# Two mixer layers and a gated attention block on eight cores: chunk ownership, first taps, own rows and unit order

## The edit

It does eight things. The first tap of each channel block goes to ACT. `LATE_GROUP` goes from 12 to 10, so that the eight chunks of the pool gate's set are multiplied on DVE; the `late` steps of the plan come two at a time. Sets are also turned between the two blocks of the PE taps. The own rows of h are computed on DVE from own rows of x and of the norm's factor (`own_h`), without the selection matmuls. The own units `br` and `rg` stand further forward in the plan: `rg` 2 in the attention, `rg` 3 ahead of the first retention scores. The four turns of h stand in a row, with four buffers, and the four mixes behind them. PE gets matmuls that nothing reads, five among the first modulation chunks and two behind the statistics of the second norm. The openings of the last slots are counted from `psb` 1 instead of `rg` 3.

```diff
-CONV_STEPS = [2 * (CONV_W - n + 1) for n in PE_TAPS]
+CONV_STEPS = [2 * (CONV_W - n) for n in PE_TAPS]
...
-    items = [("sk", 0), ("pick_h",), ("late", 2), ("split", 2), ("sv", 0), ("late_sum", 3), ("sq", 0), ("late_turn", 9), ("sq", 1), ("scores", 0), ("late", 3)]
-    fill = [("br", 0), ("br", 1), ("br", 2), ("br", 3), ("rg", 0), ("rg", 1)]
+    items = [("sk", 0), ("pick_h",), ("late", 2), ("own_h",), ("sv", 0), ("late_sum", 3), ("sq", 0), ("late_turn", 8), ("split", 2), ("sq", 1), ("br", 0), ("scores", 0), ("late", 2)]
+    fill = [("br", 1), ("br", 2), ("br", 3), ("rg", 0), ("rg", 1), ("rg", 2)]
     for g in range(GROUPS - 1):
...
+        items += [("split", 2 * g + 3), ("late", 2), ("sk", g + 1), ("late", 2), ("after", g), fill[2 * g], ("attend", g)]
+        items += [("split", 2 * g + 4), ("late", 2), ("sv", g + 1), fill[2 * g + 1], ("late_sum", 4 + g), ("scores", g + 1), ("late_turn", 9 + g)]
+        items += [("late", 2)] if g < 2 else []
...
-    items += [("split", 10), ("rk", 1), ("rq", 1), ("ret_scores", 0), ("split", 11), ("rk", 2), ("psb", 0), ("rg", 2), ("ret_scores", 1)]
-    items += [("rk", 3), ("psb", 1), ("rg", 3), ("ret_scores", 2), ("turn_h", 0), ("ret_scores", 3), ("turn_h", 1), ("mix_h", 0), ("turn_h", 2),
-              ("mix_h", 1), ("turn_h", 3), ("mix_h", 2), ("mix_h", 3)]
+    items += [("split", 10), ("rk", 1), ("rq", 1), ("rg", 3), ("ret_scores", 0), ("split", 11), ("rk", 2), ("psb", 0), ("ret_scores", 1)]
+    items += [("rk", 3), ("psb", 1), ("ret_scores", 2), ("turn_h", 0), ("ret_scores", 3)] + [("turn_h", q) for q in range(1, 4)]
+    items += [("mix_h", q) for q in range(4)]
...
-LATE_GROUP = N_MOD_GROUPS // 2
+LATE_GROUP = 10
...
+            def unread(n):
+
+                for _ in range(n):
+                    nc.tensor.matmul(ps[:, 1, 1, 0:TILE_W], mean_m[:, :], x_sb[:, 0, 0:TILE_W], start=True, stop=True, skip_group_check=True)
...
                     last.then_inc(pe_taps_done, 1)
+                    if m == 0 and mod_at[1] < set_of(LATE_GROUP) and mod_at[0] == MOD_CHUNKS * sum(MOD_SETS[mod_at[1]]):
+                        mod_turn(mod_at[1])
+                        mod_at[1] += 1
...
+                if i == 0:
+                    for _ in range(2):
+                        nc.tensor.matmul(at_ps[:, 0, :], mean_m[:, :], rs[:, :], start=True, stop=True, skip_group_check=True)
...
+            def first_taps(j):
+
+                for m in range(2):
+                    k = 2 * j + m
+                    w, db = COLS["dw"] + CONV_W * k, COLS["cv_db"] + k
+                    act.wait_ge(y_ready, k + 1)
+                    nc.scalar.activation(y_sb[:, k, :], ypad[:, m, 0:T], ACT.Identity, scale=cols[:, w:w + 1],
+                                         bias=cols[:, db:db + 1]).then_inc(first_tap, 1)
...
-                convolve(j, 0, CONV_W - PE_TAPS[j])
+                convolve(j, 1, CONV_W - PE_TAPS[j])
...
+            def own_h():
+
+                for c in range(N_CORES):
+                    src, sel = rs[:, OWN * c:OWN * c + OWN], own_const[:, O_SEL + c:O_SEL + c + 1]
+                    if c == 0:
+                        nc.vector.tensor_scalar(rs_own[:, :], src, sel, None, ALU.mult).then_inc(rs_picked, 1)
+                    else:
+                        dve.wait_ge(rs_picked, c)
+                        nc.vector.scalar_tensor_tensor(rs_own[:, :], src, sel, rs_own[:, :], ALU.mult, ALU.add).then_inc(rs_picked, 1)
+                dve.wait_ge(x_picked, N_CORES)
+                mark(nc.vector.tensor_tensor(x_gain[:, :, :], x_own[:, :, :], along(gp[:, :], OWN), ALU.mult))
...
+                mark(nc.vector.tensor_tensor(t_own[:, :, :], x_gain[:, :, :], over(rs_own[:, :], KB), ALU.mult))
+                settle()
+                c = mod_col(SHIFT[3][0], SHIFT[3][1], 0)
+                nc.vector.tensor_tensor(h_own[:, :, :], t_own[:, :, :], along(mods[:, c:c + KB], OWN), ALU.add).then_inc(h_own_ready, 1)
```

More of the change, by code:

```diff
@@ L69 @@
 WIDE = ("sk", "sv", "rk")
-STEPS = ("late", "late_sum", "late_turn", "pick_h", "split", "scores", "after", "attend", "gain2", "rope", "gates", "ret_scores", "turn_h", "mix_h", "drain", "head_squares",
+STEPS = ("own_h", "late", "late_sum", "late_turn", "pick_h", "split", "scores", "after", "attend", "gain2", "rope", "gates", "ret_scores", "turn_h", "mix_h", "drain", "head_squares",
          "head_norm", "norm2", "final")
 def plan():
-    items = [("sk", 0), ("pick_h",), ("late", 2), ("split", 2), ("sv", 0), ("late_sum", 3), ("sq", 0), ("late_turn", 9), ("sq", 1), ("scores", 0), ("late", 3)]
-    fill = [("br", 0), ("br", 1), ("br", 2), ("br", 3), ("rg", 0), ("rg", 1)]
+    items = [("sk", 0), ("pick_h",), ("late", 2), ("own_h",), ("sv", 0), ("late_sum", 3), ("sq", 0), ("late_turn", 8), ("split", 2), ("sq", 1), ("br", 0), ("scores", 0), ("late", 2)]
+    fill = [("br", 1), ("br", 2), ("br", 3), ("rg", 0), ("rg", 1), ("rg", 2)]
@@ L160, in after_tile @@
     return TILE_NO[item] + (0 if item[0] in WIDE else 1)
-SLOT_OPENS = {after_tile(("rk", 2)) + 8: (8, 10), after_tile(("rk", 3)) + 10: (7, 9), after_tile(("rg", 3)) + 12: (15, 11, 12, 13, 14),
-              after_tile(("rg", 3)) + 17: (16,)}
+SLOT_OPENS = {after_tile(("rk", 2)) + 8: (8, 10), after_tile(("rk", 3)) + 10: (7, 9), after_tile(("psb", 1)) + 12: (15, 11, 12, 13, 14),
+              after_tile(("psb", 1)) + 17: (16,)}
 RAW_SLOT = [n % 2 for n in range(N_SB + 2)]
@@ L173, in chunk_tile @@
 def chunk_tile(chunk):
[L175 to L184, removed]
+    return 2 + (chunk - N_FIRST) // 4
 def raw_slot(n):
@@ L356, in build_program @@
         rq = place("rq", var + 26 * K, 2 * RET_HEADS * OWN, F32)[:, :].rearrange("p (h c t) -> p h c t", h=RET_HEADS, c=2)
-        pick = blocks(place("pick", var + 28 * K, N_CORES * P, F32R), P)
         x_gain = blocks(place("x_gain", var + 28 * K, KB * OWN, F32), OWN)
@@ L375, in build_program @@
         rk = [blocks(place(f"rk_{i}", v1 + 4 * K * i, 2 * T, F32), T) for i in range(2)]
-        hk = [place(f"hk_{i}", v1 + (8 + 4 * i) * K, TB * TILE_W, F32)[:, :].rearrange("p (j d) -> p j d", j=TB) for i in range(2)]
+        hk_at = (v1 + 8 * K, v1 + 12 * K, v1 + 16 * K, v + 16 * K)
+        hk = [place(f"hk_{i}", o, TB * TILE_W, F32)[:, :].rearrange("p (j d) -> p j d", j=TB) for i, o in enumerate(hk_at)]
         mix = place("mix", v + 8 * K, KB * RET_HEADS * OWN, F32)[:, :].rearrange("p (k h t) -> p k h t", k=KB, h=RET_HEADS)
@@ L402, in build_program, with mix_bank @@
         o_ps = at_ps[:, 2, 0:TILE_W].rearrange("p (m c) -> p m c", m=2)
-        hk_banks = [[ps[:, 0, r, :] for r in range(2)], [at_ps[:, r, :] for r in range(2)]]
+        hk_banks = [[at_ps[:, r, :] for r in range(2)] if q == 2 else [ps[:, 0, r, :] for r in range(2)] for q in range(4)]
+        def mix_bank(q):
+            return at_ps[:, 2 - 2 * (q % 2), :]
         cols_in_s, const_in_s, own_in_s = sem("cols_loaded"), sem("consts_loaded"), sem("own_consts_loaded")
@@ L428, in build_program @@
         a_copied, sig_ready, y_ready, conv_step = sem("a_copied"), sem("sig_ready"), sem("y_ready"), sem("conv_step")
+        first_tap = sem("first_tap")
         diag_ready, pe_taps_done = sem("diag_ready"), sem("pe_taps_done")
@@ L437, in build_program @@
         own_step = sem("own_step")
-        pick_ready, x_picked, h_picked, h_own_ready, h_ffn_ready = sem("pick_ready"), sem("x_picked"), sem("h_picked"), sem("h_own_ready"), sem("h_ffn_ready")
+        x_picked, rs_picked, h_own_ready, h_ffn_ready = sem("x_picked"), sem("rs_picked"), sem("h_own_ready"), sem("h_ffn_ready")
         y_copied, y_turned, y_taken = sem("y_copied"), sem("y_turned"), sem("y_taken")
@@ L796, in mod_turn @@
                 last.then_inc(mod_summed, 1)
-            LATE_AT = {(N_POOL + 5, 0): (late_sum, 1), (N_POOL + 6, 1): (mod_turn, 7),
-                       (N_POOL + 7, 3): (late_sum, 2)}
+            LATE_AT = {(N_POOL + 2, 1): (mod_turn, 6), (N_POOL + 5, 0): (late_sum, 1), (N_POOL + 7, 3): (late_sum, 2)}
             def late_quarters(n, quarter=None):
@@ L861, in _ @@
             pe.wait_ge(csil_done, 2)
-            first_mods(range(4))
+            def unread(n):
+                for _ in range(n):
+                    nc.tensor.matmul(ps[:, 1, 1, 0:TILE_W], mean_m[:, :], x_sb[:, 0, 0:TILE_W], start=True, stop=True, skip_group_check=True)
+            unread(2)
+            for c in range(4):
+                mod_step(c)
+                if c < 3:
+                    unread(1)
             mod_turn(0)
@@ L949, in _ @@
                 elif g == 1:
-                    mod_turn(8)
+                    mod_turn(7)
                 elif g == 2:
-                    pe.wait_ge(mods_ready, 9)
+                    pe.wait_ge(mods_ready, 8)
                 for m in range(2):
@@ L1033, in wide_tile @@
                             between()
[L1035 to L1043, removed]
             def scores(g):
@@ L1104, in turn_h @@
                     pe.wait_ge(rot_read, RET_HEADS)
```

(88 more changed lines are left out.)

## The computation

```python
def _conv_mixer(h, w_in, dw, db, ln_g, ln_b, w_out):
    a, b, g = split(h @ w_in, 3)
    y = a * sigmoid(b)
    y = depthwise_conv(y, dw, width=31) + db
    y = silu(layernorm(y, ln_g, ln_b)) * silu(g)
    return y @ w_out

def _pool_mixer(h, w_in, w_grp, scale, w_out):
    v, g = split(h @ w_in, 2)
    pooled = window_means(v, (2, 4, 8, 16)) - v
    return (grouped(pooled, w_grp) * scale * silu(g)) @ w_out

# for each of the two mixers
x = x + gate * mixer(rms(x, norm_g) * (1 + scale) + shift)     # shift, scale, gate = silu(c) @ w_mod + b_mod

# second block; shift1, scale1, gate1, shift2, scale2, gate2 = silu(c_2) @ w_ada + b_ada
proj = modulate(rmsnorm(x, g_norm1), shift1, scale1) @ w_in    # sb_q, sb_k, sb_v, r_q, r_k, r_v, r_g, br
o_sb = stick_breaking_attention(sb_q, sb_k, sb_v)
o_ret = silu(r_g) * head_rmsnorm(retention(rotary(r_q), rotary(r_k), r_v))
g_sb, g_ret = split(sigmoid(br + b_branch), 2)
x = x + gate1 * ((g_sb * (o_sb @ w_proj_sb) + g_ret * (o_ret @ w_proj_ret)) @ w_out)
a, u = split(modulate(rmsnorm(x, g_norm2), shift2, scale2) @ w_ffn_in, 2)
x = rmsnorm(x + gate2 * ((silu(a) * u) @ w_ffn_out), g_final)
```

## Baseline

| what | value |
|---|---|
| median of 3 runs | 838.9 us (837.06 to 839.39) |
| profiled execution, its own time | 839.2 us |
| its span on the slowest core | 837.2 us |
| busy share of the span: PE, DVE, ACT | 95%, 56%, 32% |
| 75 to 125 us: busy PE, DVE | 50.00, 49.83 us |
| 125 to 180 us: busy PE, DVE | 55.00, 54.66 us |
| 180 to 216 us: busy PE, DVE | 36.00, 36.00 us |
| 474 to 560 us: busy PE, DVE; DMA share | 84.83, 37.28 us; 0.85 |
| 560 to 633 us: busy PE, DVE; DMA share | 72.44, 28.84 us; 0.57 |
| 700 to 760 us: busy PE; DMA share | 55.50 us; 1.00 |
| first taps on DVE (L1832), eight | 4.0 us, 544 ns each |
| a later tap on DVE (L1837) | 743 ns |
| a late chunk on DVE (L1710) | 1282 ns |

### Its profile

How to read it: one execution, slowest core, us unless ns; L and a number is a source line. 1 busy time by engine, 2 the same in 40 slices (tenths; PEclk the granted TensorE clock), 3 DMA queues, 4 the chain that set the end, 5 groups by cost and what they waited for, 6 DMA issues and landing times.

```text
span 837.2 us, 11503 instructions; the slowest of 8 cores (833.3 to 837.2 us)
## 1 busy us (share of the span) xinstructions
PE 791.2 (95%) x4854; PEld 593.9 (71%) x4854; DVE 466.5 (56%) x680; ACT 264.9 (32%) x374; POOL 34.2 (4%) x64
## 2 busy tenths in 40 slices
PE   5899999999999999999999999999999999989965
PEld 2476666566678888787898879888887786656533
DVE  0459999999687788946678463534234210220001
ACT  4245323422472543323445132322321013211101
POOL 0000000001001000110000010000000000000000
PEclk9899999999999999999999999999999999999998
DMA  8999968965525524584381989784654999999994
GB/s 235 291 334 259 251 210 263 280 186 123 162 80 174 179 85 168 186 261 155 118 279 41 318 280 318 231 261 144 197 204 155 320 339 291 334 345 335 336 329 143
DMA packets 34610, 192.57 MB, mean 230 GB/s; under 512 B 3840, under 2 KB 4096, under 8 KB 18176
## 3 DMA queue, kind: packets, MB, share of 16 engines
q1 hardware_dynamic: 25920, 155.93, 57.0%
q0 software_dynamic: 8208, 34.61, 14.7%
q10 hardware_dynamic: 432, 1.31, 0.4%
HBM read 182.13 MB, written 0.26 MB: 218 GB/s over the span
## 4 chain that ended last, share of the span: by engine, by line
PE 76%; DMA 10%; DVE 7%; ACT 3%; issue 2%; SPq 1%; DVEq 0%; ACTq 0%
PE ps L999 12%; PE ps L628 12%; PE ps L629 11%; PE ps L630 11%; DMA w_raw<-w_stream 8%; PE ps L671 7%; PE ps L678 4%; PE at_ps L888 3%; PE at_ps L757 3%; DMA gs_sb<-mod_stream 2%; PE at_ps L1133 2%; PE at_ps L1068 1%; ACT w_hi L1231 1%; PE at_ps L1056 1%; PE at_ps L1082 1%
## 5 line engine op out<-in xcount | busy, mean ns | idle before, releaser
L628 PE MATMUL ps<-h_hi,w_hi 128*128 128x512 f32 (+1 forms) x416 | 159.5, 383 | 4.4 <-DVE h_lo L1762 2.8
L629 PE MATMUL ps<-h_lo,w_hi 128*128 128x512 f32 (+1 forms) x416 | 154.0, 370 | 0.0
L630 PE MATMUL ps<-h_hi,w_lo 128*128 128x512 f32 (+1 forms) x416 | 153.9, 370 | 0.0
L1837 DVE SCALAR_TENSOR_TENSOR y_sb<-ypad,cols,y_sb 128x512 f32<-128x512 f32 x208 | 138.2, 743 | 0.0
L628 PEld LDWEIGHTS ps<-h_hi,w_hi 128*128 128x128 f32 x416 | 78.5, 189 | 24.2 <-issue 7.6
L999 PE MATMUL ps<-w_raw,h_own 128*64 128x256 f32 x736 | 85.7, 386 | 2.9 <-DVE h_own L2021 2.0
L630 PEld LDWEIGHTS ps<-h_hi,w_lo 128*128 128x128 f32 x416 | 78.6, 189 | 13.8
L629 PEld LDWEIGHTS ps<-h_lo,w_hi 128*128 128x128 f32 x416 | 78.7, 189 | 12.7 <-issue 0.5
L999 PEld LDWEIGHTS ps<-w_raw,h_own 128*64 128x64 f32 x736 | 52.1, 139 | 30.4 <-issue 5.4
L1497 ACT ACTIVATE y_copy<-ps 128x256 f32<-128x256 f32 x35 | 13.4, 384 | 179.3 <-PE ps L999 179.3
L1231 ACT ACTIVATE w_hi<-w_raw 128x2048 fp32r<-128x2048 f32 x28 | 53.5, 1910 | 39.4 <-PE ps L630 39.4
(11 more groups left out here) (249 smaller groups left out, 1184.3 us busy)
## 6 DMA issues: line engine op xcount, KB each, us to landing
w_raw<-w_stream SPq DMA_DIRECT2D x119, 1024.0 KB, 11.8
mod_chunk<-mod_stream POOLq DMA_DIRECT2D x48, 512.0 KB, 7.2
mod_chunk<-mod_stream SPq DMA_DIRECT2D x20, 512.0 KB, 6.8
w_lo<-w_raw POOLq DMA_DIRECT2D x9, 1024.0 KB, 11.4
early_chunk<-mod_stream SPq DMA_DIRECT2D x12, 512.0 KB, 5.8
y_sb<-mod_stream SPq DMA_DIRECT2D x8, 512.0 KB, 14.4
gs_sb<-mod_stream SPq DMA_DIRECT2D x8, 512.0 KB, 18.1
w_raw<-w_stream SPq DMA_DIRECT2D x6, 512.0 KB, 20.3
```

The lines of the kernel that those rows point to most:

```text
L628: nc.tensor.matmul(out_ap, a_hi, b_hi, start=start, stop=False, skip_group_check=True)
L629: nc.tensor.matmul(out_ap, a_hi, b_lo, start=False, stop=False, skip_group_check=True)
L630: last = nc.tensor.matmul(out_ap, a_lo, b_hi, start=False, stop=stop, skip_group_check=True)
L1837: nc.vector.scalar_tensor_tensor(y_sb[:, k, :], src[:, t:t + T], cols[:, w + t:w + t + 1], y_sb[:, k, :], ALU.mult, ALU.add).then_inc(conv ...
```

## On the chip

New time over old: 0.9856, so faster.

The changed kernel took 827.46 us (median of 5 runs, 824.29 to 827.69) against 838.9 us before: a ratio of 0.9856, with a 95% interval of 0.984 to 0.9872, so 11.4 us less. The profiled execution took 824.93 us with a span of 823.1 us; the two profiled executions lie 14.3 us apart, more than the medians. What follows explains the two traces.

A forecast was written before the change was run, and what follows sets the result against it. PE and DVE together were taken to bound the convolution, and the weight stream the kernel from 650 us on. The sum 838.9 - 4.5 - 3.7 - 1 - 6 = 823.7 us gave 824 us, range 815 to 833.

The forecast's parts named there:

- Convolution: In the convolution, PE loses eight chunks (4.6 us) and DVE eight first taps (4.0 us): 4.5 us off the path.
- Own rows: In the chain, the selection matmuls' 3.73 us go, since DVE has the whole first value tile to form rows: 3.7 us.
- Late chunks on VectorE: In the attention, eight chunks return on DVE (10 us), where DVE is under half busy and PE sets pace: nothing.
- Turns and mixes: At the turns and mixes of h, PE was idle 1.3 of 25 us, 0.8 for a mix copy: about 1 us.
- Tail: From 650 us on, two own units (4 MB) leave the saturated weight stream: up to 12 us, counted as 6 us.
- Unread matmuls: PE matmuls that nothing reads, among the first modulation chunks and behind the second norm: worth nothing or a little.
- The way to a slower kernel: DMA crowded from 474 to 560 us, DVE late for chunks, PE still over 15 us: about 843 us; slower 0.06.

## Looking back

### Why the prediction was right in its direction and range, and which of its steps missed

The prediction was 824 us, with a range of 815 to 833, so 15.2 us less; the changed kernel took 827.46 us against 838.9, 11.4 us less, and 14.3 us less in the profiled executions, on which the following rests. The main cause has two halves: TensorE reaches the first value unit (the first own unit of the retention's values) 6.9 us earlier, and the weight stream, which sets the end from about 650 us on, is a further 6.6 us ahead when its last tile lands (811.39 against 824.93 us). Two steps of the sum came out 2.1 and 1.5 us worse than forecast and three 0.6 to 0.7 us better; that the sum came near is in part luck.

- **Convolution, 4.5 us forecast, 5.1 us measured: right in its mechanism, near in size partly by luck.** The forecast was that TensorE and VectorE are equally long there, so that only relieving both helps. With the first taps alone on ScalarE the kernel before took 0.9996 of its time, and VectorE stood still for 6.53 us until TensorE was done. With the pool gate's chunks alone off TensorE, the stretch from the first product to the norm's statistics shortened by 1.6 us (158.26 to 156.65 us), with both changes by 5.35 us. That VectorE would hardly wait did not hold: it waits 1.5 us in all for ScalarE's first taps, so its part ends only 2.3 us earlier (150.0 us from its first product instead of 152.4), not 4. What made up for it is that TensorE had been the later one: at the end VectorE waited 4.22 us for it in the kernel before and 1.48 us in the changed one. These 2.7 us and the 2.3 us make up 5.0 of the 5.35 us.

- **Own rows, 3.7 us forecast, 1.6 us measured: this step missed.** It took the 3.73 us of the selection matmuls off the path as if nothing else had run under them. In fact TensorE has to wait for VectorE's copy of the first keys at that point. Without the matmuls it stands still 1.3 us for the copy, and 0.6 us later for the own rows themselves. In the kernel before with this part alone changed the first own unit came 1.6 us earlier as well; the time went from 840.73 to 839.37 and 840.41 us.

- **Late chunks on VectorE "nothing": this step missed as well, by about 1.5 us.** The lead of 6.7 us at the first own unit is 5.2 us at the last retention scores. With the eight chunks late, one more modulation set is summed and turned inside the attention, and both are TensorE's work. PE between these two stations, first in the kernel before, then in the changed one (us, busy and count, granted clock, DMA share, GB/s):

```profile
473.24:677.24 204.00, 202.27 (x1423) 1.00 0.75 242
```

```profile
466.59:672.06 205.47, 203.80 (x1436) 1.00 0.81 272
```

TensorE is busy 1.5 us longer, and one more sum (0.6 us) and one more turn (0.8 us) account for nearly all of it; its waits came to 1.7 us in both. VectorE did wait for late chunks, 21.4 us between 420 and 640 us where it had waited 4.4 us, and TensorE up to 1.6 us for one sum, but a wait of 1.2 us for queries went in exchange.

- **Turns and mixes, about 1 us forecast, 1.7 us measured.** From the last retention scores to the first value unit the time went from 22.75 to 21.01 us. The gap in the weight stream there closed too: its share from 675 to 700 us rose from 0.93 to 1.00.

- **Tail, 6 us forecast, 6.6 us measured: the mechanism was right, the size was partly luck.** The forecast was that two own units of 2 MB each, consumed earlier, let the stream load other tiles while it still has room. At 650 us 54.0 MB were left instead of 57.6. With the units (and the slot openings that hang on their order) put back alone, TensorE came to the value units just as early (692.68 us), but 56.1 MB were left at 650 us, the last tile landed 6.3 us later, and the kernel took 832 to 833.5 us. So about 2 MB left the saturated stretch, not 4. In the kernel before TensorE worked on `psb` 0 and `rg` 2 from 645.88 to 652.94 us without waiting for a tile, so the weights of `rg` 2 were loaded by then in any case; of the two only `rg` 3 still stood behind. The forecast halved its 12 us on account of other waits; by these numbers half of the 4 MB was never there to gain. No run moves the two units separately. In times the units are worth less than in these traces, 3 to 4 of the 11.4 us, each kernel beside the kernel before on its own chip.

- **Unread matmuls, "nothing or a little": nothing seen.** Where they stand, behind the second norm, TensorE's lead falls from 6.9 to 5.5 us; the first feed-forward units then take 7.06 us instead of 8.46, so 1.4 us come back. (In the kernel before the granted clock was 0.50 from 749.51 to 752.00 us, in the changed kernel it is 1.00 in these units.) Six more of them left the time where it was (825.82 us). No run takes them out, and those among the first modulation chunks were not tried alone.

- **The way to a slower kernel** that was named was crowded transfers between 474 and 560 us, with VectorE late for its chunks and TensorE standing still behind it. In the changed kernel VectorE was late, but TensorE hardly waited. (The 843 us named for it would be 19 us above the forecast, not 15.) A related way did decide with the units moved forward and nothing else changed: not VectorE but ScalarE waited, 18.1 us for a weight tile that the units had pushed back, TensorE 5.8 us behind it, and the kernel took 843.9 and 845.7 us. In the change, the split of that tile stands behind the turn of a modulation set, and ScalarE's wait there is 2.34 us.

The pieces of the profiled executions sum to 14.1 us; the medians lie only 11.4 us apart. The five runs of the changed kernel fall into two groups, 824.3 to 824.9 and 827.5 to 827.7 us, and the profiled one belongs to the first. What sets the second group apart was not traced and stays open.

The Trainium skill's "HBM Reference", section "Specifications (TRN2)", gives about 358 GB/s as the effective share of one core. The saturated stretches here show 335 GB/s from 675 to 700 us, with all eight cores running, a little under that figure; where bytes are turned into time here, the measured one is used.

### What to carry to other kernels

When the last stretch is a saturated stream, read the bytes still to come at its start: work that consumes stream and can run before that point is worth at most its bytes over the rate, at the same TensorE time, and only the bytes that really stood behind that point count. Before taking an operation off the critical engine, look for what ends just under it, since the wait it covers stays. Work moved to an idle engine can leave a rest on the busy one, as the sums and turns here. And when two engines fill a stretch equally, test each relief alone: either one may measure as nothing and still be needed.

### What the runs showed of the hardware that was not expected

The matmuls on the last weight tile take 2.81 us or 4.5 us for the same 24 matmuls. PE by stretch around them, first the changed kernel, then the changed kernel with the units put back (us, busy, granted clock, DMA share, GB/s):

```profile
811.00:816.00 5.00, 3.59 (x28) 1.00 0.08 34
816.00:823.00 7.00, 2.59 (x16) 0.66 0.10 37
```

```profile
817.00:824.00 7.00, 5.27 (x28) 0.76 0.02 8
818.70:821.70 3.00, 3.00 (x18) 0.50 0.00 0
824.00:831.60 7.60, 3.05 (x16) 0.60 0.09 35
```

In the first, PE waited 1.41 us before these matmuls and they ran at the full 2.4 GHz. In the second it had waited ten times for tiles from 770 us on, the last time 2.51 us, and from 818.70 to 821.70 us the granted clock was 0.50, which is 1.2 GHz; the mean of 0.76 is a mixture of the two levels. Neither the number of waits nor the length of the last one sorts the four traces: the kernel before waited ten times, the last time 0.92 us, and took 2.81 us; with eight unread matmuls behind the second norm there were four waits, the last of 1.37 us, and the matmuls took 4.50 us. The fall costs 1.7 us of the 8.5 us between the two spans. The Trainium skill's "TensorE: Matmul & The Clock Gate", Part 1, says that this gate takes two settings and none between (a limit on the whole die, which it gives as a third state, aside); the rows at 1.00 and 0.50 agree.
